# Two weight strips fed from each norm, and attention scores and square sums as rounded matmuls

## The edit

Two strips instead of one are fed from each arriving tile of the second norm (up projection). Where two strips were already fed together (output projection, latent projection), the products of the high input tile are issued before the low tile is waited for. The first attention's scores are made of three fp32r matmuls, with the high parts made on ScalarE and the low parts on VectorE. The neighbour attention's square sums are made of two fp32r matmuls, with a second square on ScalarE (rounded) and the low part on GpSimd; the sums of the keys move behind the scores. Some semaphores are merged.

```diff
-        def product_two(pe, banks, n, ready):
+        def product_two(pe, banks, n, high, low, done):
             for k in range(KT):
-                pe.wait_ge(s[ready[0]], ready[1] + k + 1)
+                mh, ml = hx(k)
+                at = slice(k * P, (k + 1) * P)
+                pe.wait_ge(s[high], done + k + 1)
                 for o in range(2):
-                    done = product(pe, ps[:, banks[o], :], n + o, 0, P, KT, hx, ks=(k, k + 1))
+                    slot = (n + o) % RING
+                    pe.matmul(ps[:, banks[o], :], w_high[:, slot, at], mh, start=k == 0, stop=False)
+                    pe.matmul(ps[:, banks[o], :], w_low[:, slot, at], mh, start=False, stop=False)
+                pe.wait_ge(s[low], done + k + 1)
+                for o in range(2):
+                    mm = pe.matmul(ps[:, banks[o], :], w_high[:, (n + o) % RING, at], ml, start=False, stop=k == KT - 1)
...
+            pe.wait_ge(low_made, N_UP + 2)
+            product_two(pe, (0, 1), N_UP, "norm_high", "norm_low", 16)
+            for m in range(2, 4):
+                pe.wait_ge(low_made, N_UP + m + 1)
+                pe.wait_ge(s["z_done"], m - 1)
+                product(pe, ps[:, m, :], N_UP + m, 0, P, KT, hx).then_inc(strip_used, 1)
-            with pe.Fori(0, 11) as i:
+            with pe.Fori(0, 10) as i:
...
             def a_scores(j, t, first=False):
                 if t == 0:
-                    pe.wait_ge(s["j_staged"], j + 1)
+                    pe.wait_ge(s["j_low"], j + 2)
...
-                for h in range(2):
-                    mm = pe.matmul(ps[:, h, 0:w], q_st[h * HD:(h + 1) * HD, t * P:(t + 1) * P],
-                                   k_t[h * HD:(h + 1) * HD, (t + 1) * P - w:(t + 1) * P], start=True, stop=True)
+                for q_, k_, one_, end in ((qs_high, ks_high, True, False), (qs_high, ks_low, False, False),
+                                          (qs_low, ks_high, False, True)):
+                    for h in range(2):
+                        d = slice(h * HD, (h + 1) * HD)
+                        mm = pe.matmul(ps[:, h, 0:w], q_[d, q], k_[d, k], start=one_, stop=end)
...
             def sums(i, c, m):
-                pe.wait_ge(s["q_sq"], i * 4 + (2 * c + m + 1))
+                pe.wait_ge(s["q_sq_low"], i * 4 + (2 * c + m + 1))
                 pe.wait_ge(s["q_kept"], i * 4 + (2 * c + m + 1))
-                if m:
-                    mm = pe.matmul(ps[:, 7, :], blocks[:], sq[:, 1, 0:S], start=True, stop=True)
...
+                for part in (sq_high, sq_low):
+                    one_, end = part is sq_high, part is sq_low
+                    if m:
+                        mm = pe.matmul(ps[:, 7, :], blocks_r[:], part[:, 0:S], start=one_, stop=end)
...
                     # TensorE, pair(i, c): neighbour attention
-                    if more and t in (1, 2):
-                        sums(i, c + 1, t - 1)
+                    if more and t == 2:
+                        sums(i, c + 1, 1)
                     ...
                     turn(i, c, t)
                     if t < 3:
                         scores(i, c, t + 1)
                     ...
+                    if more and t == 1:
+                        sums(i, c + 1, 0)
...
             # GpSimd, neighbour attention
+            def squares_low(i, c, m):
+                pool.wait_ge(s["q_sq"], i * 8 + (4 * c + 2 * m + 2))
+                n = (L, S)[m]
+                pool.tensor_tensor(sq_low[:, 0:n], sq[:, m, 0:n], sq_high[:, 0:n].bitcast(F32), ALU.subtract)\
+                    .then_inc(s["q_sq_low"], 1)
...
                     bias_table(i, c + 1)
+                    squares_low(i, c + 1, 0)
                     make_low(pool, ahead, i * 8)
                 if c:
                     y_parts(i, c - 1)
                 if more:
+                    squares_low(i, c + 1, 1)
                     make_low(pool, ahead + 1, i * 8)
...
             # ScalarE
-                        act.activation(q_st[:], q_t[:, bass.ds(j + 1, 1), :], ACT.Copy).then_inc(s["j_staged"], 1)
+                        act.activation(qs_high[:], q_t[:, bass.ds(j + 1, 1), :], ACT.Copy).then_inc(s["j_staged"], 1)
...
                 act.activation(dst, src, ACT.Square).then_inc(s["q_sq"], 1)
+                dst = halves(sq_high[:, 0:L]) if m == 0 else sq_high[:, 0:S]
+                act.activation(dst, src, ACT.Square).then_inc(s["q_sq"], 1)
...
             square(0, 0, 0)
+            root_ln(0, 0, 0)
             square(0, 0, 1)
-            root_ln(0, 0, 0)
...
             # VectorE, first attention
                     elif more:
                         a_bias(j, c + 1)
+                        q_low(j, c + 1)
                         a_masked(j, c + 1, 0, N_GATE + 4 * c + 3 + 4)
...
+            def q_low(j, c):
+                dve.wait_ge(s["j_staged"], j + (c + 2))
+                dve.tensor_tensor(qs_low[:].rearrange("p (o q) -> p o q", o=1), q_t[:, bass.ds(j + c, 1), :],
+                                  qs_high[:].bitcast(F32).rearrange("p (o q) -> p o q", o=1), ALU.subtract)\
+                    .then_inc(s["j_low"], 1)
```

More of the change, by code:

```diff
@@ L92, in program @@
         eps = sb("eps", [P, 1])
+        blocks_r = sb("blocks_r", [P, P], F32R)
         cv = sb("cv", [P, C_V + V_ROWS])
@@ L114, in program @@
             q_t = sb("q_t", [P, 4, S], F32, one)
-            v_f = sb("v_f", [P, S], F32, one)
+            with ExitStack() as a:
+                v_f = sb("v_f", [P, S], F32, a)
+            ks_low = sb("ks_low", [P, S], F32R, one)
             v_tok = sb("v_tok", [P, 4, P], F32, one)
@@ L135, in program @@
                 ws_t = sb("ws_t", [P, 8, P], F32, a)
-                q_st = sb("q_st", [P, S], F32, a)
+                qs_high = sb("qs_high", [P, S], F32R, a)
+                qs_low = sb("qs_low", [P, S], F32R, a)
+                ks_high = sb("ks_high", [P, S], F32R, a)
                 bias_h = sb("bias_h", [P, 2, 2 * P], F32, a)
@@ L206, in program @@
             nq_f, nvf = scaled[:, 0, 0:S], scaled[:, 1, :]
+            sq_high = y_high[:, 6:8, :].rearrange("p a q -> p (a q)")
+            sq_low = y_low[:, 6:8, :].rearrange("p a q -> p (a q)")
             with ExitStack() as a:
@@ L355, in product @@
             return done
-        def product_two(pe, banks, n, ready):
+        def product_two(pe, banks, n, high, low, done):
             for k in range(KT):
-                pe.wait_ge(s[ready[0]], ready[1] + k + 1)
+                mh, ml = hx(k)
+                at = slice(k * P, (k + 1) * P)
+                pe.wait_ge(s[high], done + k + 1)
                 for o in range(2):
-                    done = product(pe, ps[:, banks[o], :], n + o, 0, P, KT, hx, ks=(k, k + 1))
+                    slot = (n + o) % RING
[4 more added lines that the diff above has]
+                    mm = pe.matmul(ps[:, banks[o], :], w_high[:, (n + o) % RING, at], ml, start=False, stop=k == KT - 1)
                     if k == KT - 1:
-                        done.then_inc(strip_used, 1)
+                        mm.then_inc(strip_used, 1)
         def product_wide(pe, bank, n, col, step, tiles, high, low, ks=None):
@@ L385, in program @@
         names = """consts_in more_in ident_in x_in x_rest_in meta_in ones_set in_turned x_ready cols_ready gain_ready
-            meta_ready ws_cut ws_turned ws_ready
+            meta_ready ws_cut ws_made
             norm_sq norm_sum norm_added norm_root norm_scaled norm_high norm_low
@@ L389, in program @@
             mix_high
-            i1_sq i1_sum i1_ln i1_root i1_normed v_copied v_turned v_ready
-            j_staged j_bias a_scored a_masked a_part a_exp a_sink_exp a_probs a_turned
+            i1_sq i1_sum i1_ln i1_root i1_normed v_made
+            j_staged j_low j_bias a_scored a_masked a_part a_exp a_sink_exp a_probs a_turned
             a_copied a_summed a_y a_high a_low gate_kept
@@ L400, in program @@
             om_added rel_in nb_ready
-            q_sq q_kept q_sum q_root q_normed n_high n_low nv_kept nv_turned nv_high_ nv_low_ g_part g_done
+            q_sq q_sq_low q_kept q_sum q_root q_normed n_high n_low nv_kept nv_turned nv_high_ nv_low_ g_part g_done
             t_scored t_masked t_neg t_exp t_inv t_probs t_turned t_copied_a t_meta t_copied_b t_summed t_y
@@ L740, in _ @@
             bias_table(0, 0)
-            for n in range(N_OM + 6, N_NA + 5):
+            for n in range(N_OM + 6, N_NA + 3):
                 make_low(pool, n)
+            squares_low(0, 0, 0)
+            make_low(pool, N_NA + 3)
+            squares_low(0, 0, 1)
+            make_low(pool, N_NA + 4)
             low_of(0, 0, 0)
@@ L814, in _ @@
                         mm = pe.transpose(ps[:, 6 + g // 4, (g % 4) * P:(g % 4 + 1) * P], ws_raw[:, g, :], ident[:])
-                    mm.then_inc(s["ws_turned"], 1)
+                    mm.then_inc(s["ws_made"], 1)
             pe.wait_ge(s["more_in"], 16 * N_MORE)
@@ L836, in sv_turn @@
                 elif c == 1:
```

(65 more changed lines are left out.)

## What the kernel has to compute

```python
# first block: windowed attention, 8 query heads on 2 key heads, blocks of 128 queries
q = rmsnorm(q.reshape(B, S, 8, 64), q_gain); k = rmsnorm(k.reshape(B, S, 2, 64), k_gain)
scores = einsum('bnqhgd,bnkhd->bnhgqk', qb, kb) * 64 ** -0.5      # then ALiBi, mask, softmax with sinks
...
x = x + merged @ w_out
z = rmsnorm(x, ffn_norm) @ w_up                                  # then a causal convolution of 3 taps
gate, val = split(conv(z)); x = x + (silu(gate) * val) @ w_down
# second block: one norm feeds latent attention and neighbourhood attention
h = rmsnorm(concat([meta, x]), norm_w); proj = h @ w_in           # split into q_lat, kv_lat, k_pe, gates, na_q, na_k, na_v
q = rmsnorm(na_q.reshape(B, L, 16, 64), q_w); k = rmsnorm(na_k.reshape(B, L, 16, 64), k_w)
# neighbourhood attention on a grid 64 wide plus 16 meta tokens, gated; then @ w_out
```

## The kernel as it stood

| | |
|---|---|
| median of 3 runs | 1414.36 us (1412.99 to 1416.44) |
| profiled execution: its own time, its span | 1412.37 us, 1410.6 us |
| granted TensorE clock, mean | 0.982 |
| TensorE busy | 1335.9 us (95%) |
| VectorE, ScalarE, GpSimd busy | 777.8 us (55%), 507.1 us (36%), 606.6 us (43%) |
| DMA | 105.38 MB, mean 75 GB/s |
| chain that ended last | PE 81%, DVE 6%, issue 5%, POOL 3%, ACT 3%, DMA 1% |

### Profiler output for the unedited kernel

The page is one execution under the profiler, slowest core; times in us unless marked ns, Lnnn a source line. Parts: engine busy times, 40 slices in busy tenths (PEclk is TensorE's granted clock), DMA queues, the critical chain, the costliest instruction groups (busy, mean ns, idle before and its releaser), DMA issues.

```text
span 1410.6 us, 20322 instructions
## 1 busy us (share of the span) xinstructions
PE 1335.9 (95%) x6862; PEld 1076.8 (76%) x6862; DVE 777.8 (55%) x1507; ACT 507.1 (36%) x1066; POOL 606.6 (43%) x367
## 2 busy tenths in 40 slices
PE   7999999998999999999985899999899999999987
PEld 6877777785888888888874677777677888888865
DVE  4237775645556565511142677777425776666761
ACT  3233334213333333200023566666103444444420
POOL 5423332353444444555530444443265555544411
PEclk9999999999999999999997999999899999999999
DMA  6422222232333333333230111111043322222112
GB/s 177 107 66 76 70 65 75 75 90 61 103 89 99 94 89 101 96 102 95 85 105 16 45 46 31 45 30 45 15 130 89 83 68 64 71 71 70 48 33 69
DMA packets 196560, 105.38 MB, mean 75 GB/s; under 512 B 18982, under 2 KB 194444, under 8 KB 196508
## 3 DMA queue, kind: packets, MB, share of 16 engines
q1 hardware_dynamic: 196060, 104.00, 25.8%
q0 software_dynamic: 432, 0.69, 0.3%
q10 hardware_dynamic: 16, 0.00, 0.0%
HBM read 102.57 MB, written 2.10 MB: 74 GB/s over the span
## 4 chain that ended last, share of the span: by engine, by line
PE 81%; DVE 6%; issue 5%; POOL 3%; ACT 3%; DMA 1%; SPq 0%; DVEq 0%; POOLq 0%; ACTq 0%
PE ps L352 19%; PE ps L353 19%; PE ps L354 18%; PE ps L374 9%; PE ps L1237 2%; PE ps L1248 1%; POOL w_low L339 1%; PE ps L1265 1%; PE ps L1267 1%; PE ps L1266 1%; POOL y_low L660 1%; PE ps L898 1%; POOL sq L641 1%; PE ps L920 1%; PE ps L1291 1%
## 5 line engine op out<-in xcount | busy, mean ns | idle before, releaser
L339 POOL TENSOR_TENSOR w_low<-w_raw,w_high 128x1024 fp32r<-128x1024 f32 x183 | 447.8, 2448 | 547.3 <-DVE w_high L334 547.2
L352 PE MATMUL ps<-h_high,w_high 128*128 128x512 f32 x864 | 352.9, 408 | 11.4 <-DVE h_low L475 8.4
L353 PE MATMUL ps<-h_low,w_high 128*128 128x512 f32 x864 | 343.5, 398 | 0.0
L354 PE MATMUL ps<-h_high,w_low 128*128 128x512 f32 x864 | 341.9, 396 | 0.0
L334 DVE CAST w_high<-w_raw 128x1024 fp32r<-128x1024 f32 x183 | 136.9, 749 | 138.0 <-PE ps L354 74.0
L352 PEld LDWEIGHTS ps<-h_high,w_high 128*128 128x128 f32 x864 | 163.3, 189 | 61.6 <-issue 20.5
L354 PEld LDWEIGHTS ps<-h_high,w_low 128*128 128x128 f32 x864 | 163.7, 189 | 37.6
L353 PEld LDWEIGHTS ps<-h_low,w_high 128*128 128x128 f32 x864 | 163.5, 189 | 35.0 <-issue 1.7
L2054 DVE SCALAR_TENSOR_TENSOR z<-ps,cv,z 128x511 f32<-128x511 f32 x44 | 33.0, 750 | 97.8 <-ACT z L1518 97.8
L1518 ACT ACTIVATE z<-ps,cv 128x512 f32<-128x512 f32 x44 | 34.3, 779 | 121.9 <-PE ps L354 121.7
L354 PE MATMUL ps<-m_high,w_low 128*128 128x512 f32 x176 | 69.4, 395 | 0.0
(11 more groups left out here) (338 smaller groups left out, 2508.7 us busy)
## 6 DMA issues: line engine op xcount, KB each, us to landing
w_raw<-in_w_in_dram SPq DMA_DIRECT2D x150, 256.0 KB, 3.2
w_raw<-in_w_up_dram SPq DMA_DIRECT2D x88, 256.0 KB, 3.2
w_raw<-in_w_out_dram SPq DMA_DIRECT2D x44, 256.0 KB, 3.0
w_raw<-in_w_down_dram SPq DMA_DIRECT2D x32, 256.0 KB, 3.0
w_raw<-in_w_down_dram SPq DMA_DIRECT2D x16, 192.0 KB, 2.6
rel<-in_rel_bias_dram SPq DMA_DIRECT2D x8, 384.0 KB, 3.2
x_tok<-in_x_dram SPq DMA_DIRECT2D x4, 512.0 KB, 5.7
w_raw<-in_w_ob_dram SPq DMA_DIRECT2D x8, 256.0 KB, 2.9
```

Source lines behind the costliest of these rows:

```text
L339: pool.tensor_tensor(w_low[:, n % RING, :], w_raw[:, n % RAW, :], w_high[:, n % RING, :].bitcast(F32), ALU.subtract).then_inc(low_made, 1)
L352: pe.matmul(acc, wh, mh, start=first and k == 0, stop=False)
L353: pe.matmul(acc, wh, ml, start=False, stop=False)
L354: done = pe.matmul(acc, wl, mh, start=False, stop=last and k == tiles - 1)
```

## Forecast, written ahead of the run

TensorE, busy 95% of the span, was taken to bound the kernel. Savings of 6.3, 1, 1 and 0.8 us against added 6.3, 3.6 and 1.9 gave about +2.5, less a half for a vanished wait: 1416.5 us, range 1409 to 1424.

## Timing with the edit

Change in run time: +0.48%.

The changed kernel takes 1420.74 us (median), beside 1413.24 us of the kernel before in the same rounds: 1.0048 times as long, 95% interval 1.0035 to 1.0060, about 6.8 us more. One of the 20 executions of the changed kernel took 4558.28 us and is left out of the ratio. The profiled execution is among the longer ones of its kernel: 1423.32 us, span 1421.3 us, against 1412.37 and 1410.6 us before, so its stages explain 10.7 us.

A forecast was written before the change was run, and what follows sets the result against it.

The forecast's parts named there:

- three idles of 2.1 us: First attention, head changes: scores wait for VectorE's low half behind gate copy and bias table, 2.1 us each, 6 us added.
- the one idle of 4 us in the up projection: Up projection: strip 2 waits for strip 0's convolution, starts about 1.3 us later; half clock adds another 2.3 us.
- the forecast's terms: First attention: waits at three head changes add 6 us; shorter scores (0.63 to 0.55 us) save some 1 us.
- the neighbour attention's first pair: Neighbour attention, first pair: GpSimd's low squares, made after the bias table, hold the square sums 1.9 us.
- the prologue's square root: Neighbour attention's prologue: the square root no longer waits for the second square, 1 us saved.
- the up projection's new wait: Up projection: strips 0 and 1 end together, TensorE idles 4 us for strip 0's convolution; 3.6 us added with half clock.
- what the rounded matmuls save in the square sums: Neighbour attention: each square sum falls from 0.86 to 0.47 us; sixteen sums save 6.3 us.
- The strongest way to slower: Neighbour attention: GpSimd's low squares hold the sums in every pair, seven more waits of 1.9 us, giving 1430 us.
- the norm's high half first: Third norm: its projection starts on the high half, 0.8 us earlier.

## Review

### Why the prediction was right about the waits and wrong about their price

The change was forecast at 1416.5 us, no change that counts; it took 1420.74 us, 0.48% longer (0.35 to 0.60%), inside the range of 1409 to 1424 but on the slower side.

**Main cause: VectorE's low half of the queries, queued behind a gate copy and a bias table, holds the first attention's scores at three head changes.** In the trace TensorE idles 6.4 us there, 2.0 to 2.2 us each time. With the low half made ahead of those two the kernel took 1412.49 us, level with the kernel before (ratio 0.9999, 0.9989 to 1.0010); with plain scores 1410.80 us (0.9985, 0.9975 to 0.9995); and plain scores with nothing but that wait put back took 1421.12 us (1.0049, 1.0037 to 1.0061), as slow as the whole change. What the rounded scores themselves cost is little: without the wait they and the plain ones are not told apart (1412.49 and 1410.80 us).

**The step that failed: each of these waits was priced at its own length.** The forecast charged 6 us for three idles of 2.1 us and kept the half clock for the one idle of 4 us in the up projection, since the profile before showed it after an idle of 3.77 us. The idles came as forecast; but in the changed kernel's trace the granted clock falls to 0.60 to 0.72 in the 5 us stretches after all three, and the first attention is 10.8 us longer than before, where the forecast's terms made about 5. Another execution, of the kernel with one strip at a time in the up projection, has the same 6.4 us of waits with the clock at 1.00, and its first attention is 4.7 us longer. So an idle of 2 us may cost 2 us or nearly 4. The Trainium skill, "TensorE: Matmul & The Clock Gate", section "HAM oscillation — how this bites in real kernels", tells of a matmul loop that falls back to the half rate at every recurring wait of about 3 to 5 us. The measurement here differs: waits of 2.0 to 2.2 us did it too, three times in three in the changed kernel's profiled execution, once in three with plain scores and the wait put back, and never with one strip at a time. The same page, section "Part 1: The HAM clock gate (the "warmup" mystery)", says that the monitor's window runs freely and that the cold stretch of one and the same kernel therefore varies from run to run. No run here shows that window, but the spread agrees: executions of the changed kernel go from 1411.60 us at a mean granted clock of 0.984 to 1425.45 us at 0.973.

**How much the half clock adds on average was not settled.** With 16 idle matmuls put into each wait the clock stayed at 1.00 and the first attention was 4.7 us longer than before, but the kernel's time, ratio 1.0042 against 1.0048, is within the intervals. The granted clocks, averaged over the executions of each kernel, point both ways: 0.9784 for the changed kernel and 0.9788 with the low half made ahead, which is 7 us faster, but 0.9772 with the wait put back on plain scores and 0.9809 without it, which is 9 us faster. As an estimate, the share of the clock times 1415 us, that is under 1 us of the 7 in the one pair and about 5 of the 9 in the other.

**The same omission in the neighbour attention's first pair.** GpSimd's low squares behind the bias table were forecast to hold TensorE 1.9 us; they held it 1.93 us, and the clock fell after it (0.66 in 1110 to 1115 us). The stretch became 3.2 us longer, where the wait less the shorter sums would make about 1. In the experiments' traces it was 1.5 to 2.0 us longer in the three where the clock stayed up after that idle and 3.1 to 3.2 us in the three where it fell.

**A term that did not come: the prologue's square root.** The forecast took off 1 us because the first square root of the neighbour attention's first pair would no longer stand behind the second square. In the kernel before it had waited for the sum of squares, not for the square, and TensorE's wait for it is the same before and after (lines of the kernel before, then of the changed one):

```profile
1064.57 0.70 ACT L1742 ACTIVATE root<-ps,eps 128x528 f32<-128x528 f32 x1 [0.29 <-PE ps L1291]
...
1065.33 0.51 PE L374 MATMUL ps<-h_high,w_high 128*128 128x264 f32 x2 [0.79 <-ACT root L1742]
```

```profile
1080.01 0.51 PE L388 MATMUL ps<-h_high,w_high 128*128 128x264 f32 x2 [0.79 <-ACT root L1784]
```

From that pair's first sum to its first scores the changed kernel takes 0.8 us less, which its two shorter sums make by themselves.

**Right: the up projection's new wait.** Strips 0 and 1 end together, so strip 2 had to wait 4 us for strip 0's convolution: it waited 4.02 us. The stage became 2.5 us longer in the trace, 3.6 forecast (2.1 to 4.4 in the traces of four other kernels with the same code there), and with one strip at a time again as long as before. Without that wait, on the kernel with the early low half, the ratio fell from 0.9999 to 0.9964 (0.9951 to 0.9977). The table load in that wait took 1.28 us. The Trainium skill, "ScalarE: Activation LUTs", section "What ACT_TABLE_LOAD costs", gives about 1283 ns for the load: this trace agrees. The same section counts about 1380 ns of drain on top for every switch, which the measurement does not bear out: the next load, at 370.11 us, starts 0.02 us after the work before it, and its activation follows 0.01 us after its end.

**Right: what the rounded matmuls save in the square sums.** The forecast had 0.86 us falling to 0.47 a sum, about 0.8 us a pair; the seven pairs behind the first became 5.2 us shorter in the changed kernel's trace, and 5.2 to 5.4 us in those of all experiments. The Trainium skill, "FP8 and Floating Point Precision", section "TensorE Precision Notes", has true FP32 take four passes through the array: 0.86 us for 512 columns, nearly four times the 0.23 us of one rounded matmul, agrees. The strongest way to slower, low squares holding every pair (1430 us), did not come: no sum waited after the first pair.

**Right: the norm's high half first.** The third norm with the latent projection, which no longer waits for the low tile to begin, became 0.8 us shorter, as forecast; in the other traces it was 0.5 to 1.8 us shorter.

**Not in the forecast:** the first scores of all wait 1.5 us for the first low half, where they had waited 0.41 us for a square root; in the changed kernel's trace the stretch up to the first weighing became 0.9 us longer.

**Not explained:** the latent attention, whose code is the same, is 2.1 us longer in the changed kernel's profile, with the clock at 0.51 from 805 to 810 us after a wait of 3.0 us that the kernel before has too, without that fall. With plain scores and no wait the clock did not fall there either, and the stretch was 0.1 us longer than before; in the five other kernels it fell, and the stretch was 1.4 to 2.2 us longer. The last output is 1.4 to 1.7 us shorter in all traces than in the one of before, where the clock was at 0.67 from 1365 to 1370 us. What makes the clock fall in one execution and not in another stays open. That these two nearly cancel in the changed kernel's profile is luck.

### What to carry to other kernels

Before an operand is made in one more step, see where that step stands in its engine's queue: here 0.68 us of subtraction at each of three head changes cost 7 us in all because of the gate copy and the bias table ahead of it, and nothing when it was moved ahead of them. Price a new idle of TensorE of 2 us or more at up to twice its length, and expect the time to spread, since the clock may or may not fall. When two results are made to end together, look for the wait that relied on one of them being early.

### What the runs showed of the hardware that had not been expected

Idles of 2.0 to 2.2 us on TensorE were followed by the half level of the granted clock in all of three cases in one execution, with matmuls of 512 columns 0.43 us apart instead of 0.23 us; in two other executions idles of the same length left it at 1.00 in two of three cases and in all three. TensorE's total busy time showed none of it, 1335.7 us against 1335.9 us before: matmuls at the half clock are busy for longer, and the shorter square sums took off about as much.
